# Layer 1 weights by Pool's gathers with row numbers past the table on idle cores, and the second expert query in four parts

**Profiler page.** The page is one execution under the profiler, slowest core; times in us unless marked ns, Lnnn a source line. Parts: engine busy times, 40 slices in busy tenths (PEclk is TensorE's granted clock), DMA queues, the critical chain, the costliest instruction groups (busy, mean ns, idle before and its releaser), DMA issues.

```text
span 1617.5 us, 11529 instructions; the slowest of 8 cores (1220.6 to 1617.5 us)
## 1 busy us (share of the span) xinstructions
PE 1193.5 (74%) x3698; PEld 569.3 (35%) x3698; DVE 850.4 (53%) x1496; ACT 416.0 (26%) x857; POOL 284.3 (18%) x265
## 2 busy tenths in 40 slices
PE   4989999979887777777777667759688445564465
PEld 3767878656432223232222222224332101111011
DVE  4748767366866666665543434432203656553444
ACT  3736756354222122112111111111310211110111
POOL 2041110001432112121122212200001212222120
PEclk9999999999999999999998898979799657876667
DMA  9987665588899999999999999999792999999792
GB/s 275 304 240 212 218 217 183 182 289 279 358 430 428 427 427 428 427 429 429 427 416 341 342 341 368 428 422 381 326 385 89 424 419 429 428 428 394 309 364 83
DMA packets 51676, 555.02 MB, mean 343 GB/s; under 512 B 6384, under 2 KB 6576, under 8 KB 9248
## 3 DMA queue, kind: packets, MB, share of 16 engines
q0 software_dynamic: 31584, 413.18, 63.9%
q1 hardware_dynamic: 20032, 141.11, 24.4%
HBM read 551.90 MB, written 2.36 MB: 343 GB/s over the span
## 4 chain that ended last, share of the span: by engine, by line
DMA 55%; PE 29%; issue 7%; DVE 5%; ACT 2%; POOL 1%; another core or an unknown queue 0%; POOLq 0%; DVEq 0%; ACTq 0%
DMA raw<-in_uv,idx 32%; DMA wide_w<-in_uv,idx 13%; PE ps L1261 5%; PE ps L948 5%; PE ps L508 4%; PE ps L510 4%; PE ps L509 4%; DMA wide_h<-in_uv,idx 4%; PE ps L496 3%; DMA raw<-in_uv,lone 2%; DVE raw L1215 1%; DMA bias_sb<-bias_rows 1%; DMA bias_rows<-brow_sb 1%; DMA g_row<-in_g_ffn 1%; PE ps L703 1%
## 5 line engine op out<-in xcount | busy, mean ns | idle before, releaser
L1261 PE MATMUL ps<-raw,diag 128*128 128x512 f32 (+1 forms) x768 | 344.7, 719 | 190.3 <-ACT diag L1238 185.9
L1215 DVE CUSTOM_DVE_ANT_0 raw<-raw,xg 128x2048 f32<-128x2048 f32 x96 | 220.0, 2292 | 207.4 <-DMA raw<-in_uv,idx 207.3
L1261 PEld LDWEIGHTS ps<-raw,diag 128*128 128x128 f32 (+1 forms) x768 | 118.9, 194 | 412.9 <-ACT diag L1238 272.2
L1242 ACT ACTIVATE ga<-ua,rstd 128x1 f32<-128x1 f32 x192 | 56.5, 294 | 761.7 <-DVE ua L1215 761.7
L1261 PE MATMUL ps<-wide_h,diag 128*128 128x512 f32 (+1 forms) x384 | 171.0, 712 | 79.5 <-ACT diag L1238 71.3
L1261 PE MATMUL ps<-wide_w,diag 128*128 128x512 f32 (+1 forms) x384 | 171.1, 713 | 78.4 <-ACT diag L1238 78.4
L1192 POOL DMA_INDIRECT raw<-in_uv,idx x94 | 112.6, 1198 | 621.7 <-PE ps L1261 235.4
L446 DVE TENSOR_TENSOR wlo<-raw,whi 128x1024 fp32r<-128x1024 f32 x128 | 163.0, 1279 | 87.8 <-ACT whi L439 87.2
L508 PE MATMUL ps<-whi,hT 128*128 128x512 f32 x384 | 164.0, 427 | 17.5 <-DVE wlo L446 15.4
L1215 DVE CUSTOM_DVE_ANT_0 wide_w<-wide_w,xg 128x2048 f32<-128x2048 f32 x48 | 110.0, 2292 | 113.6 <-DMA wide_w<-in_uv,idx 113.6
L1215 DVE CUSTOM_DVE_ANT_0 wide_h<-wide_h,xg 128x2048 f32<-128x2048 f32 x48 | 110.0, 2293 | 105.1 <-DMA wide_h<-in_uv,idx 100.8
(11 more groups left out here) (243 smaller groups left out, 934.6 us busy)
## 6 DMA issues: line engine op xcount, KB each, us to landing
raw<-in_qkv SPq DMA_DIRECT2D x48, 1024.0 KB, 13.9
raw<-in_o SPq DMA_DIRECT2D x24, 1024.0 KB, 5.5
raw<-in_pq SPq DMA_DIRECT2D x24, 1024.0 KB, 10.6
raw<-in_bq SPq DMA_DIRECT2D x8, 1024.0 KB, 17.0
bias_sb<-bias_rows POOLq DMA_DIRECT2D x32, 128.0 KB, 10.3
raw<-in_kv SPq DMA_DIRECT2D x4, 1024.0 KB, 18.3
wide_w<-in_bq SPq DMA_DIRECT2D x4, 1024.0 KB, 24.6
wide_h<-in_bq SPq DMA_DIRECT2D x4, 1024.0 KB, 17.1
```

The source lines that it names most:

```text
L1215: nc.vector.tensor_tensor_reduce(out=rows, in0=rows, in1=xg[:, :], scale=1.0, scalar=0.0, op0=ALU.mult, op1=ALU.add, accum_out=b["ua"][:, ...
L1242: nc.scalar.activation(b["ga"][:, k:k + 1], b["ua"][:, k:k + 1], ACT.Gelu_apprx_tanh, scale=rstd[:, norm:norm + 1]).then_inc(gelu_done, 1)
L1261: last = nc.tensor.matmul(to, peers[layer]["diag"][:, k % DIAGS, 0:width], place(unit)[:, q * NB:(q + 1) * NB], start=(k == 0), stop=(k == ...
```

**Timings so far.**

| | us |
|---|---|
| median of 3 runs | 1605.38 (1605.12 to 1632.34) |
| profiled execution | 1619.31 |
| its span on the slowest core (core 4) | 1617.5 |
| the other even cores | 1593.2, 1583.3, 1588.9 |
| the odd cores | 1220.6 to 1224.1 |

**Reference program.**

```python
q = (xt @ w_query).reshape(PEER_TOKEN_BLOCK, PEER_HEADS, 2, PEER_HALF)
sc = jnp.einsum('thpd,pnd->thpn', q, sub_keys).astype(jnp.float32)
s_top, i_top = lax.top_k(sc, PEER_TOPK)
cand = s_top[:, :, 0, :, None] + s_top[:, :, 1, None, :]
...
s_fin, j = lax.top_k(cand.reshape(PEER_TOKEN_BLOCK, PEER_HEADS, flat), PEER_TOPK)
experts = jnp.take_along_axis(cand_idx.reshape(PEER_TOKEN_BLOCK, PEER_HEADS, flat), j, axis=-1)
g = jax.nn.softmax(s_fin, axis=-1)
ue = u[experts]
ve = v[experts]
a = jax.nn.gelu(jnp.einsum('thkd,td->thk', ue, xt).astype(jnp.float32))
return jnp.einsum('thk,thkd->td', (g * a).astype(ve.dtype), ve)
```

**Modification.** Three things change.

First, POOL issues the 52 weight units of layer 1 as gathers, behind layer 0's expert gathers and ahead of layer 1's. A unit is 128 rows of 8 KB, and `unit_idx` holds their numbers: 128 i + p on a core with a job, 16384 more on one without. The bound is the last row of that weight. The numbers are one more constant, which DVE turns into integers.

Second, `pq1` is multiplied in four parts of 256 columns, one head each, in two PSUM banks in turn. Head 0 is selected after the first part. Parts 1 to 3 are taken out of PSUM by DVE behind that selection.

Third, the four spread matmuls stand behind the units of part 1, and ACT copies their results.

```diff
 def by_queue(name):
-    return name in PIECE0 or name in OWN0
+    return name in PIECE0 and name != "kv"
...
-        def xs_spread_dve(v, g):
-            v.wait_ge(xs_spread, g + 1)
-            nc.vector.tensor_copy(quarter(xg, g), ps[:, SPREAD_BANKS[g], :]).then_inc(xg1_ready, 1)
+        def xs_spread_act(a, g):
+            a.wait_ge(xs_spread, g + 1)
+            nc.scalar.copy(quarter(xg, g), ps[:, SPREAD_BANKS[g], :]).then_inc(xg1_ready, 1)
...
-        def pq1_take_dve(v, half):
-            v.wait_ge(own_used, OWN0["pq1"] + (half + 1) * HALF_UNITS)
...
+        def pq1_take_dve(v, part):
+            v.wait_ge(own_used, OWN0["pq1"] + (part + 1) * PART_UNITS)
+            nc.vector.tensor_scalar(peer1["pqr"][:, part // 2, part % 2 * PART:(part % 2 + 1) * PART], ps[:, PQ1_BANKS[part % 2], 0:PART],
+                                    rstd[:, N_PQ1:N_PQ1 + 1], None, ALU.mult).then_inc(pq1_taken, 1)
...
             g.wait_ge(psc_done, 4)
             g.dma_start(subk[:, :, :], d["subk"][1]).then_inc(subk_in, 16)
+            g.wait_ge(rows_ready, 1)
+            for name, units in (("kv", QUARTERS),) + tuple((name, OWN_UNITS) for name in OWN_WEIGHTS):
+                for i in range(units):
+                    unit = RING_AT[name, i]
+                    wait_free(g, unit)
+                    g.indirect_dma_start(place(unit), None, d[name].rearrange("u p n -> (u p) n"),
+                                         bass.IndirectOffsetOnAxis(ap=unit_idx[:, i:i + 1], axis=0),
+                                         bounds_check=units * P - 1, oob_is_err=False).then_inc(landing(unit), 16)
             experts_pool(g, 1)
...
             pq1_take_dve(v, 0)
             for step in range(IDX_STEPS):
                 select_step(v, 1, 0, step, mark, marked)
-            pq1_take_dve(v, 1)
+            for part in range(1, PARTS):
+                pq1_take_dve(v, part)
             v.wait_ge(xg1_ready, QUARTERS)
...
+            def pq1_units(part):
+                if part >= 2:
+                    pe.wait_ge(pq1_taken, part - 1)
+                for u in range(PART_UNITS):
+                    own_unit_pe(pe, "pq1", part * PART_UNITS + u, (PQ1_BANKS[part % 2],), lambda k: pq1T[:, k % 8, k // 8, :],
+                                PARTS * u, PARTS, PART)
+                    if part == 0 and u == 0:
                         sum1_pe(pe)
...
+                    if part == 1:
+                        if u == 0:
+                            part_turn_pe(pe, 0)
+                        if u == 1:
+                            part_scores_pe(pe, 0)
+                        xs_spread_pe(pe, u)
+                    if part >= 2 and u == 0:
+                        part_turn_pe(pe, part - 1)
+                    if part >= 2 and u == 1:
+                        part_scores_pe(pe, part - 1)
...
-            "beyond": np.full((P, 1), NKEYS if job is None else 0, np.float32)}
+            "beyond": np.full((P, 1), NKEYS if job is None else 0, np.float32),
+            "unit_rows": ((EXPERTS if job is None else 0) + P * np.arange(OWN_UNITS)[None, :] + np.arange(P)[:, None]).astype(np.float32)}
```

More of the change, by code:

```diff
@@ L1043, in half_turn_act, with own_bank @@
[L1043 to L1048, removed]
-            pe.wait_ge(subk_in, 32)
-            for x in range(4):
-                last = nc.tensor.matmul(ps[:, 5 + 2 * half, x * P:(x + 1) * P], peer1["pqT"][:, half, x, :], subk[:, x % 2, :],
-                                        start=True, stop=True)
+        def own_bank(part):
+            return 2 * (part % 2)
@@ new lines, in part_turn_act, with part_scores_pe @@
+        def part_turn_act(a, part):
+            a.wait_ge(pq_turned, 4 + part + 1)
+            nc.scalar.copy(peer1["pqT"][:, part // 2, part_blocks(part), :].rearrange("p x t -> p (x t)"),
+                           ps[:, 4 + own_bank(part), 0:PART]).then_inc(pqT_ready, 1)
+        def part_scores_pe(pe, part):
+            pe.wait_ge(pqT_ready, 4 + part + 1)
+            pe.wait_ge(subk_in, 32)
+            if part >= 2:
+                pe.wait_ge(sc_copied, 4 + part - 1)
+            for x in range(2):
+                last = nc.tensor.matmul(ps[:, 5 + own_bank(part), x * P:(x + 1) * P], peer1["pqT"][:, part // 2, part % 2 * 2 + x, :],
+                                        subk[:, x, :], start=True, stop=True)
@@ L1053, in half_scores_pe, with part_scores_act @@
             last.then_inc(psc_done, 1)
-        def half_scores_act(a, half):
-            a.wait_ge(psc_done, 4 + half + 1)
-            nc.scalar.copy(peer1["sc"][:, 4 * half:4 * half + 4, :].rearrange("p x n -> p (x n)"),
-                           ps[:, 5 + 2 * half, 0:HALF]).then_inc(sc_copied, 1)
+        def part_scores_act(a, part):
+            a.wait_ge(psc_done, 4 + part + 1)
+            nc.scalar.copy(peer1["sc"][:, 2 * part:2 * part + 2, :].rearrange("p x n -> p (x n)"),
+                           ps[:, 5 + own_bank(part), 0:PART]).then_inc(sc_copied, 1)
@@ L1113, in select_step @@
                 if step == 0:
-                    v.wait_ge(sc_copied, 4 * layer + head // 2 + 1)
+                    v.wait_ge(sc_copied, (head // 2 + 1, 4 + head + 1)[layer])
                 if step >= 2:
@@ L1452, in _ @@
             root1_act(a)
-            for half in range(2):
-                half_turn_act(a, half)
-                half_scores_act(a, half)
+            for part in range(PARTS):
+                part_turn_act(a, part)
+                part_scores_act(a, part)
+                if part == 0:
+                    for q in range(QUARTERS):
+                        xs_spread_act(a, q)
             experts_act(a, 1, N_PQ1)
@@ L1626, in _ @@
             residual_own()
-            for q in range(QUARTERS):
-                xs_spread_dve(v, q)
             mean1_dve(v)
@@ L1734, in attend1 @@
                 o1_units(KVH - 1)
[L1736 to L1746 removed]
+            def pq1_units(part):
+                if part >= 2:
+                    pe.wait_ge(pq1_taken, part - 1)
[3 more added lines that the diff above has]
+                    if part == 0 and u == 0:
+                        sum1_pe(pe)
+                    if part == 1:
[8 more added lines that the diff above has]
+                        part_scores_pe(pe, part - 1)
             pe.wait_ge(start_in, 16)
@@ L1765, in _ @@
             pe.wait_ge(pq1_op, 1)
-            pq1_units(0)
-            pq1_units(1)
-            half_turn_pe(pe, 1)
-            half_scores_pe(pe, 1)
+            for part in range(PARTS):
+                pq1_units(part)
+            part_turn_pe(pe, PARTS - 1)
+            part_scores_pe(pe, PARTS - 1)
             experts_pe(pe, 1)
@@ L1852 @@
         "pq0": as_units(x["peer_w_query"][0]), "bq": as_rows(x["b_w_q"][0]), "o1": as_rows(x["b_w_o"][0]),
-        "pq1": as_halves(x["peer_w_query"][1]),
+        "pq1": as_parts(x["peer_w_query"][1]),
     }
```

49 lines of the change are left out of this document (24 added, 25 removed).

**After the run.** Run time went down by 5.0%.

The changed kernel takes 0.950 of the time before (95% interval 0.936 to 0.963; its four executions 1525.6 to 1546.1 us, median 1528.1; four of the kernel before, beside them, 1605.1 to 1632.3). From the median of 1605.4 that the prediction started from, 0.950 is 1525 us. Faster was forecast, and faster it is; but 1546 was 18 us too high, and the median lies 2 us under the range's lower end of 1530. In some executions the cores of one die run longer than those of the other, whatever the kernel; the ratios leave these out, and of run e2 too few are left for a ratio, so it is read by its trace.

The account below looks back on a forecast made before the run. Even cores set the end, bound by DMA, mostly expert gathers, but by PE and DVE in the selection chain before layer 1's first gather. Terms 30 + 18 + 11 = 59 us bring 1605 to 1546, range 1530 to 1573.

Parts of the forecast that it names:

- Term A: Before the layer change: odd cores stop reading layer 1 weights, even cores keep 428 GB/s instead of 342; 30 us.
- Term B: End of layer 0: weights queue behind the last gathers instead of beside them, so last slots land sooner; 18 us.
- rival 1: Behind layer 0's gathers: weights come late, `bq` having no time to spare; 1560 us in all, chance 0.15.
- rival 4: Weight units through POOL do not overlap, each paying 5.85 us; slower, 1658 us in all, chance 0.03.
- Term C: Start of layer 1: only a quarter of the query precedes the first selection, 16.8 us instead of 28.2; 11 us.
- the cover: Start of layer 1: queued gathers last until gather 8's data start, 1277.3 against 1274 + 3.4 us; just enough.
- Rival 2: Start of layer 1: slot 0 late, queue dry, the query gain only 3 us; 1554 us in all, chance 0.11.
- Rival 3: Odd cores fetch their layer 1 weights after all, so that gain is 0; 1576 us in all, chance 0.05.
- The gathers after slot 8 keep 4.89 us a slot.: Layer 1's later expert slots: pace stays 4.89 us, so the earlier first gather carries to the end.

Follow-up runs that it names:

- e2: Changed kernel with row numbers inside the table on idle cores too, so they read the 52 weight units; four executions 1559 to 1604 us.
- e1: Changed kernel with the 52 layer 1 weight units back on SyncE's queue, idle cores reading them too; 0.994 of before, 1600 us against 1610.
- e8: Changed kernel once more, unaltered, on another chip; 0.9495 of before, 1528.9 to 1533.4 us, its profiled execution 1555.
- e7: Changed kernel with the first query part's transposes and scores directly behind its fourth unit on TensorE; 1523.4 us in one execution.
- e4: Changed kernel with five POOL memsets behind each layer 1 gather, to hold the idle cores longer; 1528.3 us in one execution.
- e10: Changed kernel with six memsets behind layer 0's gathers 24 to 111, five behind layer 1's, 18 behind the last; 0.945 of before, median 1524 us.
- e5: Changed kernel with five memsets behind every gather of both expert layers and 30 more behind the last; 1523.7 us in one execution.
- e11: Changed kernel, first part's scores ahead; six memsets behind layer 0's gathers 8 to 117, five and six alternating behind layer 1's; 0.941 of before, median 1508.2 us.
- e3: Kernel before with weights moved to POOL's gathers and past the table on idle cores, query still in two halves; 0.973 of before, median 1559.7 us.
- e6: Changed kernel with six memsets behind every gather of both expert layers and 30 behind the last; 0.956 of before, 1527.5 to 1543.9 us.

**Why the prediction was right, and where it was not.**

Term A, 30 us: 27.4 measured between e2 and the changed kernel, just under its lower bound of 28. The mechanism is as told, 342 against 428 GB/s for as long as the neighbour reads.

Term B, 18 us: 17.6 against e1 and 22.0 against before, 19.8 over both; the 20 us were right, and the 2 taken off them for late `bq` units were not: PE goes from `kv` to `pq1` in 104.8 us on core 4 (105.0 before). So rival 1 did not come. Nor did rival 4: core 4 moved 420 GB/s from 1011 to 1160 us, from the first weight gather to the last `pq1` unit, or 1 MB every 2.5 us. The 2.0 us that the Trainium skill (DMA: Bandwidth & Descriptors, Anatomy of one DMA — SWDGE (gpsimd) path) sets down for each DMA are not paid one behind the other where several are in flight.

Term C, 11 us: 11.8 in the changed kernel, 13.0 in e1. The clock makes the difference: e8, the changed kernel too, takes 24.2 us from `pq1` to the gather on two cores and 25.5 on two, at a granted clock of 0.75 and 0.50 in the first 5.9 us. Its inner steps were less good. A unit of 256 columns was taken at 2.3 us from a row with a start and an end in it; 1.9 to 2.1 is the measure, close to the lower bound of 1.87, for which only columns count. That the selection came within 0.3 us of its forecast is partly luck: the first unit's 3.68 us at the lower clock made up for 0.2 to 0.4 us too much on each of the others. So slot 0 came 5 us sooner than forecast and the cover was 4.7 us where it was called just enough. Rival 2 did not come, and e7 shows where it begins. Rival 3 falls by core 5's 1 GB/s.

Together the terms bring the first layer 1 gather from 1243.7 to 1182.1 in the mean of the four cores, 61.7 us against a forecast of 59. On core 4 it came at 1183 for 1187.

The step that failed is the one that carries this to the end: "The gathers after slot 8 keep 4.89 us a slot." They do not, in either kernel. Beyond 4.9 us a slot, the late slots took 17.9, 15.2, 42.2 and 21.5 us on cores 0, 2, 4, 6 before, and 10.2, 0, 14.9 and 19.6 after. The mean falls by 13 us, the stretch from the first gather to the end by 12.2, and the mean span of the four by 73.8, the sum of 61.7 and 12.2 but for 0.1. The slowest core fell by 92, since core 4 before had two runs of late slots. The spread of 34 us between cores 2 and 4 was seen, and put into the range as a margin to both sides; it had a cause that DVE's slots between 1270 and 1600 us of the kernel before show.

Why there were fewer late slots after is shown in part. That they follow the end of the idle cores is shown: held longer, the idle cores moved the first ones later (e4, e10) or, it seems, past the last slot (e5, e11). The memsets that run on the working cores too are not what keeps them away, since in e4 and e10 late slots stand among them. A second run of them, past 1440 us, stands in two of four working cores before, in two of e1, one of e3, and none of after and e7, whose slots are over by 1520; a kernel that ends sooner leaves less room for it. But the first run shrank as well, and e8's profiled execution of the changed kernel has late slots past 1440 us on three cores and gains nothing from the first gather to the end: much of it is chance from execution to execution, and that the change itself makes fewer late slots is not shown. What loads one DMA engine once a neighbour has ended, and whether a core's own neighbour does it or any of the four, is open; it was not tried.

**What to carry to other kernels.**

Before a term is subtracted from the end, look whether cores with the same bytes end at the same time; if not, lay their slots side by side, since the slowest core's surplus is no constant of the kernel. A core with no work of its own still counts: when it reads, it takes a fifth of its neighbour's bandwidth (342 of 428 GB/s), and when it ends early, late slots follow on its neighbour, so it may pay to let it end with the others. The price of a cheaper head start is the cover behind it: count issue, latency and the place that comes free, not one of them.

**What the hardware showed that was not expected.**

One DMA engine of 16 at half pace (packets of 16 KB in 1.27 us in place of 0.61) leaves the busy share at 1.00 and the bandwidth at 415 of 428 GB/s, and yet doubles the time of a gather that needs all of them (9.7 for 4.9 us). The distance between slots tells, and at the end the one engine that still works: a share of 0.06 and 27 GB/s from 1498 us on core 6, and the same from 1562 us on core 6 before.

Such runs began 43 to 105 us behind the end of the idle neighbour in 24 of 32 traces, whether that end was at 1220 or at 1297 us, and none began behind it where it lay at 1450 or later (e6, e11).

Memsets of 128x512 on POOL, 0.57 us each and five behind every gather, show no cost on the working cores: 322 us from the first gather to the end with them (e5), and 322 on the best core without them (core 0 of e3).
